# Half of the z projection moved into the RMSNorm stage of a hybrid SSD and stick-breaking layer, with its weights loaded ahead of x

## The diff under test

The z weights' first half is loaded right after the first x tile's transfer is issued, and x tiles from the third on wait for its first part; the first block of xbc weights is loaded later, behind hT[4]. Stage A computes the 16 z units of that half, one per tile of x (two at tiles 3 and 4), and nine xbc projections move to the last three tiles and behind them. Stage B has half of the z units, and each stores 512 columns by itself. The time-step chain stands behind the silu of its iteration, and two of its copies go to ScalarE. In the attention stretch the first chunk's preparation of the decay rows (`pre_`) goes to the end of its list, `ssdn` is loaded last, the masks of phase 1 are placed ahead of the sums, and the projection pieces at a phase switch move from the first group to the second.

```diff
-    def load_w(segs, src=None):
+    def load_w(segs, src=None, r=()):
...
-    B_szd = [Buf() for _ in range(NT)]
+    B_szd = [[Buf(), Buf()] for _ in range(NT)]
...
-    zst = [sb("zst%d" % i, [128, 1024], BF16) for i in range(2)]
-    B_zst = [[Buf(), Buf()] for _ in range(2)]
+    zst = [sb("zst%d" % i, [128, 512], BF16) for i in range(4)]
+    B_zst = [Buf() for _ in range(4)]
+    zn = [0]
+    zlate = []
...
-    def a_load(t):
-        K.dma("sp", xbuf[t % NXB], x_d[t * 128:(t + 1) * 128, :], w=[B_xbuf[t % NXB]])
+    def a_load(t, r=()):
+        K.dma("sp", xbuf[t % NXB], x_d[t * 128:(t + 1) * 128, :], r=list(r), w=[B_xbuf[t % NXB]])
...
-    def z_unit(u):
-        t, hf = u // 2, u % 2
-        bank = 6 + hf
-        proj_tok(wz, [B_wz[hf]], hf * 512, 512, t, ps[bank][:], bank)
-        zs, bz = zst[t % 2], B_zst[t % 2]
-        K.op("act", lambda e: e.activation(out=zs[:, hf * 512:(hf + 1) * 512], in_=ps[bank][:], func=AF.Silu),
-             r=[B_ps[bank]], w=[bz[hf]])
-        if hf == 1:
-            K.dma("sp", sz_dr[t * 128:(t + 1) * 128, :], zs[:], r=bz, w=[B_szd[t]])
+    def z_mm(t, hf):
+        k_ = zn[0] % 4
+        bank = 6 + zn[0] % 2
+        zn[0] += 1
+        proj_tok(wz, [B_wz[hf]] if hf else [B_wz0a, B_wz[0]], hf * 512, 512, t, ps[bank][:], bank)
+        zlate.append((t, hf, k_, bank))
+
+    def z_out():
+        while zlate:
+            t, hf, k_, bank = zlate.pop(0)
+            K.op("act", lambda e, k_=k_, bank=bank: e.activation(out=zst[k_][:], in_=ps[bank][:], func=AF.Silu),
+                 r=[B_ps[bank]], w=[B_zst[k_]])
+            K.dma("sp", sz_dr[t * 128:(t + 1) * 128, hf * 512:(hf + 1) * 512], zst[k_][:], r=[B_zst[k_]], w=[B_szd[t][hf]])
+
+    def z_unit(t, hf):
+        z_mm(t, hf)
+        z_out()
...
+    def dt_soft2():
...
     K.op("pool", lambda e: e.memset(mhalf[:], -0.5), w=[B_mhalf])
     a_load(0)
     K.dma("pool", cb[:], cst_d, w=[B_cb])
+    K.dma("pool", wz[:, 0:4, 0:512], w_in_v[:, 0:4, 0:512], w=[B_wz0a])
+    K.dma("pool", wz[:, 4:8, 0:512], w_in_v[:, 4:8, 0:512], w=[B_wz[0]])
     K.dma("sp", npre[:], npre_d, w=[B_npre])
     a_load(1)
-    a_load(2)
+    a_load(2, [B_wz0a])
...
-    xw_blk[0] = load_w([(C_XBC, 512)])
...
+    zt = list(range(NT))
+    first9 = [(b, g) for g in range(3) for b in range(3)]
...
             if t + 1 + NXB < NT:
                 a_load(t + 1 + NXB)
+        z_out()
         if t >= 0:
             a_evac(t)
         if t == 11:
             K.dma("pool", wz[:, :, 1024:1040], w_in_v[:, :, C_DT:C_DT + 16], r=[B_hT[8]], w=[B_wz[2]])
             xw_blk[1] = load_w([(C_XBC + 512, 512)])
-            for hf in range(2):
-                K.dma("pool", wz[:, :, hf * 512:(hf + 1) * 512], w_in_v[:, :, hf * 512:(hf + 1) * 512], w=[B_wz[hf]])
-        if t >= 4 and t % 4 < 3:
-            proj_g(t % 4, t // 4 - 1, "dve")
+            K.dma("pool", wz[:, :, 512:1024], w_in_v[:, :, 512:1024], w=[B_wz[1]])
+        if t == 4:
+            xw_blk[0] = load_w([(C_XBC, 512)], r=[B_hT[4]])
+        for _ in range(2 if 3 <= t < 5 else 1 if t >= 5 else 0):
+            z_mm(zt.pop(0), 0)
+        for _ in range(2 if t >= 13 else 0):
+            proj_g(*first9.pop(0), "dve")
+    z_out()
...
+    while first9:
+        proj_g(*first9.pop(0), "act")
     for cbk in range(3):
         proj_g(cbk, 3, "dve" if cbk == 0 else "act")
+        if cbk == 0:
+            while zt:
+                z_unit(zt.pop(0), 0)
...
+        if i == 3:
+            dt_soft2()
...
         if 3 <= nb < 12:
-            z_units(1)
             proj_g(nb, 2, "act")
             proj_g(nb, 3, "act")
             z_units(1)
         if i == 0:
             dt_proj()
-            z_units(2)
-        elif i == 2:
-            dt_soft()
-        elif i == 3:
-            dt_cum()
-        elif i == 4:
-            dt_rows()
+            z_units(1)
         elif i == 7:
             item_load(0)
             item_load(1)
@@ -725,8 +744,14 @@
             if i == 10:
                 item_load(2)
                 item_load(3)
-            z_units(6)
+            z_units(3)
         silu(i)
+        if i == 2:
+            dt_soft()
+        elif i == 4:
+            dt_cum()
+        elif i == 5:
+            dt_rows()
...
-    K.dma("sp", ssdn[:], ssdn_d, w=[B_ssdn])
...
-            sp_ = [[], [], []] + pre_ + sp_
+            sp_ = [[], [], [], [], [], [], [], [(scores,)], [(mscf,)], [(xwf,)], [(yinit, 0)], [(state, 0)], [(statea, 0)],
+                   [(state, 1), (yinit, 1)], [(statea, 1)], [(nextload,)]] + pre_
...
+    K.dma("sp", ssdn[:], ssdn_d, w=[B_ssdn])
...
+    def masks():
+        for T in late:
+            T["age"] += 1
+        while late and late[0]["age"] >= 2 - late[0]["ph"]:
+            mask(late.pop(0))
...
-            if first:
-                bg_step(grp[0]["hp"], 4 * 512)
+            if prv_[0]["idx"] == 0 and not prv_[0]["u"]:
+                bg_step(grp[0]["hp"], 5 * 512)
+            elif first:
+                pass
...
+            masks()
             for T in grp:
                 sums(T)
             prep_cum(grp[0], True)
-            for T in grp:
-                prep_qk(T)
+            prep_qk(grp[0])
+            if first:
+                bg_step(grp[0]["hp"], 512)
+            prep_qk(grp[1])
             prep_cum(grp[1], False)
...
-        for T in late:
-            T["age"] += 1
-        while late and late[0]["age"] >= 2 - late[0]["ph"]:
-            mask(late.pop(0))
+        if ph == 0:
...
+        if ph == 0:
+            masks()
```

More of the change, by code:

```diff
@@ L271, in load_w @@
             if si == 0:
-                o = K.dma("pool", wst[i][:, :, off:off + n], srcv[:, :, c0:c0 + n], w=B_wst[i])
+                o = K.dma("pool", wst[i][:, :, off:off + n], srcv[:, :, c0:c0 + n], r=list(r), w=B_wst[i])
             else:
@@ L479, in build @@
     B_wz = [Buf(), Buf(), Buf()]
+    B_wz0a = Buf()
     xraw = [sb("xraw%d" % i, [128, 3 + L]) for i in range(3)]
@@ L629, in dt_cum @@
              r=[B_ps[7]], w=[B_exa])
-        K.op("dve", lambda e: e.tensor_copy(out=dts[:, 0, :, :].rearrange("p t h -> p (t h)"), in_=ps[6][:, 0:256]),
-             r=[B_ps[6]], w=[B_cs, B_dts])
+        copy_op("act", dts[:, 0, :, :].rearrange("p t h -> p (t h)"), ps[6][:, 0:256], [B_ps[6]], [B_cs, B_dts])
     def dt_rows():
@@ L641, in dt_rows @@
                 identity=CF(CI_ID)), r=[B_cs, B_cf], w=[B_ps[6]])
-        K.op("dve", lambda e: e.tensor_copy(out=csT, in_=ps[6][:, 0:256].rearrange("p (k l) -> p k l", k=2)),
-             r=[B_ps[6]], w=[B_csT] + B_xbuf)
+        copy_op("act", csT, ps[6][:, 0:256].rearrange("p (k l) -> p k l", k=2), [B_ps[6]], [B_csT] + B_xbuf)
         K.dma("sp", cs_dr.rearrange("(k p) l -> p k l", k=2), csT, r=[B_csT], w=[B_csd])
@@ L680, in build @@
     K.dma("sp", bgate[:], bgate_d, w=[B_bgate])
+    while first9:
+        proj_g(*first9.pop(0), "act")
     for cbk in range(3):
         proj_g(cbk, 3, "dve" if cbk == 0 else "act")
+        if cbk == 0:
+            while zt:
+                z_unit(zt.pop(0), 0)
     if upto == "A":
         return finish([dump_bf("hT", hT[:], [128, 8, L], B_hT)])
-    zq = list(range(32))
+    zq = [(t, 1) for t in range(NT)]
     def z_units(n):
@@ L690, in z_units @@
             if zq:
-                z_unit(zq.pop(0))
+                z_unit(*zq.pop(0))
     ident(0)
@@ L793, in load_chunk @@
         K.dma("sp", btk[k_][:], bt_dr[rows, :], r=[B_btd[b][half] for b in range(2)], w=[B_btk[k_]])
-        K.dma("sp", sz[k_][:], sz_dr[rows, :], r=[B_szd[c]], w=[B_sz[k_]])
+        K.dma("sp", sz[k_][:], sz_dr[rows, :], r=B_szd[c], w=[B_sz[k_]])
     def heads(ap):
```

## What the kernel has to compute

```python
h = rmsnorm(x, norm_pre)
proj = einsum('bld,de->ble', h, w_in)          # 8720 columns
z_ssd, xbc, dt_raw, q, k, v, z_sb, gates = split(proj)
xbc = silu(causal_conv4(xbc) + conv_b)         # 1536 channels
xs, bm, cm = split(xbc)
dt = softplus(dt_raw + dt_bias); a = -exp(a_log)
y = ssd_scan(xs, dt, a, bm, cm, d_skip)
y = gated_group_rmsnorm(y, z_ssd, ssd_norm, 2) # y * silu(z), then RMSNorm
y_ssd = y @ w_ssd_proj
o = stick_breaking(q, k, v)                    # 16 heads of 64, causal
y_sb = (o * silu(z_sb)) @ w_sb_proj
merged = sigmoid(g_ssd) * y_ssd + sigmoid(g_sb) * y_sb
return x + rmsnorm(merged @ w_out, norm_post)
```

## Where the time went without the edit

| | before |
|---|---|
| median of 3 runs | 1405.3 us (1401.11 to 1406.82) |
| the profiled execution, its time | 1403.68 us |
| its span, slowest core (core 3) | 1402.1 us |
| spans of the 8 cores | 1386.0 to 1402.1 us |
| busy, share of the span | PE 90%, ACT 62%, DVE 59%, POOL 8% |
| DMA engines busy in 0-20, 20-40, 40-60 us | 0.91, 1.00, 0.75 |
| last projection of stage A ends, convolution starts | 68.9 us |
| last projection of stage B ends | 191.7 us |
| the engines pass the fence | 246.3 us |
| PE busy in 20-40, 40-60, 60-80 us | 11.28, 14.45, 15.01 us |

### Profiler output for the unedited kernel

The page is one execution under the profiler, slowest core; times in us unless marked ns, Lnnn a source line. Parts: engine busy times, 40 slices in busy tenths (PEclk is TensorE's granted clock), DMA queues, the critical chain, the costliest instruction groups (busy, mean ns, idle before and its releaser), DMA issues.

```text
span 1402.1 us, 22893 instructions; the slowest of 8 cores (1386.0 to 1402.1 us)
## 1 busy us (share of the span) xinstructions
PE 1267.5 (90%) x7236; PEld 524.2 (37%) x7236; DVE 825.6 (59%) x1386; ACT 864.3 (62%) x1081; POOL 107.3 (8%) x187
## 2 busy tenths in 40 slices
PE   2798989799999999999999999998789899999997
PEld 1344445333333333334333334332224344444443
DVE  2576862567866876786687687577551122233256
ACT  6466642687887887788788788778863221221222
POOL 2200000000000001000000000000001000010022
PEclk9999999899999999999999999998889999999999
DMA  9841673522332314141231211216009911172263
GB/s 232 147 87 50 101 133 76 102 67 47 63 53 49 64 37 79 34 82 37 43 70 37 67 35 48 51 40 118 17 16 170 235 17 16 15 85 21 97 233 151
DMA packets 117636, 109.35 MB, mean 78 GB/s; under 512 B 67984, under 2 KB 96016, under 8 KB 117520
## 3 DMA queue, kind: packets, MB, share of 16 engines
q1 hardware_dynamic: 65376, 83.51, 21.7%
q0 software_dynamic: 52144, 24.38, 16.3%
HBM read 103.81 MB, written 28.44 MB: 94 GB/s over the span
## 4 chain that ended last, share of the span: by engine, by line
PE 65%; ACT 12%; issue 8%; DMA 7%; DVE 7%; SPq 1%; DVEq 0%; POOL 0%; ACTq 0%; POOLq 0%
PE ps L311 15%; PE ps L1036 9%; PE ps L1024 7%; PE ps L1042 6%; ACT spF L1076 6%; PE ps L1097 5%; PE ps L317 4%; PE ps L396 4%; PE ps L1269 4%; PE ps L1243 4%; PE ps L1238 4%; DMA wst<-w_in 3%; ACT spD L1076 2%; DVE Ssum L1061 2%; PE ps L377 2%
## 5 line engine op out<-in xcount | busy, mean ns | idle before, releaser
L1076 ACT ACTIVATE wtb<-ps 128x1024 bf16<-128x1024 f32 (+2 forms) x320 | 283.8, 896 | 125.0 <-PE ps L1024 92.3
L311 PE MATMUL ps<-hT,wst 128*128 128x512 bf16 x1152 | 264.0, 384 | 16.6 <-DMA yn_feat<-ynst 4.6
L1024 PE MATMUL ps<-qT,kT 64*128 64x512 bf16 (+3 forms) x1280 | 208.8, 359 | 29.4 <-ACT spF L1076 11.8
L1076 ACT ACTIVATE spF<-ps 128x1024 bf16<-128x1024 f32 x192 | 182.9, 1029 | 9.4 <-PE ps L1024 9.2
L311 PEld LDWEIGHTS ps<-hT,wst 128*128 128x128 bf16 x1152 | 112.8, 99 | 155.9 <-issue 26.6
L396 PE MATMUL ps<-hT,wst 128*128 128x512 bf16 x512 | 154.4, 383 | 0.0
L1252 ACT ACTIVATE gs<-ps,bgate 128x512 f32<-128x512 f32 x64 | 43.9, 687 | 171.5 <-PE ps L311 140.3
L1042 PE MATMUL ps<-Ssum,cb 128*128 128x512 bf16 (+2 forms) x512 | 143.6, 363 | 0.0
L1255 DVE TENSOR_TENSOR tt<-ps,gs 128x512 f32<-128x512 f32 x64 | 44.1, 691 | 157.6 <-ACT gs L1252 157.6
L1024 PEld LDWEIGHTS ps<-qT,kT 64*128 64x128 bf16 x1280 | 54.3, 94 | 187.7 <-issue 183.4
L1061 DVE TENSOR_TENSOR Ssum<-Ssum,spF 128x1024 bf16<-128x1024 bf16 x168 | 115.5, 687 | 11.9 <-DVE Ssum L1061 5.7
(11 more groups left out here) (123 smaller groups left out, 1494.3 us busy)
## 6 DMA issues: line engine op xcount, KB each, us to landing
seg<-cs_rows SPq DMA_DIRECT2D x32, 512.0 KB, 5.2
wst<-w_in POOLq DMA_DIRECT2D x32, 256.0 KB, 7.2
wst<-w_in POOLq DMA_DIRECT2D x5, 1024.0 KB, 12.3
region<-x SPq DMA_DIRECT2D x8, 512.0 KB, 12.1
xmore<-x SPq DMA_DIRECT2D x8, 512.0 KB, 13.6
sz_rows<-zst SPq DMA_DIRECT2D x16, 256.0 KB, 3.0
xs_rows<-xst SPq DMA_DIRECT2D x16, 256.0 KB, 3.3
xsc<-xs_rows SPq DMA_DIRECT2D x16, 256.0 KB, 4.0
```

Source lines behind the costliest of these rows:

```text
L311: K.op("pe", lambda e, c=c: e.matmul(ps[bank][:], lhsT=wt[:, c, coff:coff + 128], rhs=hT[:, c, g * 512:(g + 1) * 512], start=(c == 0), sto ...
L1024: K.op("pe", lambda e, a_=a_, pr=pr: e.matmul(ps[b0 + a_][:, q0:512], lhsT=kT[par][pr, c * 128:(c + 1) * 128], rhs=qT[par][pr, qs:qs + nq] ...
L1076: K.op("act", lambda e: e.activation(out=dst, in_=psall[:, b0:b0 + 2, q0:512], func=fn), r=[B_ps[b0], B_ps[b0 + 1]], w=[bd])
```

## Expected

Up to the fence a sequence of limits was taken to bound the kernel, TensorE in the conv iterations. Net 19 us there, 4 us after and 3 us at the switches sum to 26 us: 1379 us, predicted 1380 us, range 1361 to 1398.

## Measured

Change in run time: -3.0%.

The changed kernel takes 1361.68 us (median of 4 runs), the kernel before 1403.2 us (median of 4 on the same chip); the ratio is 0.970, 95% interval 0.9667 to 0.9734. Measured once more later on, the ratio was 0.971 (0.9677 to 0.974). The profiled execution took 1360.86 us, its span is 1359.3 us on core 2.

The account below looks back on a forecast made before the run.

Parts of the forecast that it names:

- up to the fence: Everything before the fence at 246.3 us: 40 us saved, 20 us back in the first stage, net about 19 us.
- At the switches I count 3 us: Sixteen phase switches of attention: projection columns fill TensorE's 17.8 us wait for wtb but leave their old place; 3 us gained.
- The saving of 40 us behind the first stage: Conv iterations, tail and time-step chain before the fence: fewer z units and the moved chain save 40 us in sum.
- nine z units: Nine conv iterations, paced by TensorE: one z unit of 1.73 us less in each, 15.6 us saved.
- the time-step chain: Chain moved behind silu: two stretches of about 6 us go largely off TensorE, about 5 us saved.
- the tail: Tail before the fence: six z units dropped (10.4 us) and most of an 8.62 us hold-up by a z store.
- the 8.62 us behind a store of z: In the tail, a store of z holds up the z units for 8.62 us; most of it was to go.
- The cost of the first stage: First stage: more ScalarE work per x tile, 2 MB more DMA, nine products moved; end 69 to about 89 us, 20 us lost.
- Behind the fence: After the fence, the 10.29 us row load no longer stands in front of VectorE's queue: 4 us gained.
- The rival: Weights starve ScalarE, products bunch on one bank, first stage ends near 105 us, switches lose 0.5 us each: 1412 us; slower 0.06.

## Looking back

### Why the forecast was right in direction and too small in size

Forecast were 1380 us (1361 to 1398) from 1405.3 us; measured were 1361.68 us. The time lies in the range, at its lower edge, and the gain is 41.5 us instead of about 25. The largest cause had been given the smallest term. In the two profiles the terms are, forecast and measured: up to the fence 19 and 10.0 us, behind it up to the first attention output 4 and 6.1 us, in the attention loop 3 and 28.6 us, behind the last output 0 and -1.9 us. That the sum still fell into the range is luck: an error of 26 us in the loop was offset by one of 9 us ahead of it.

**The main cause** is the order of work in the attention loop. Between the first and the last attention output the slowest core took 748.4 us before and 719.8 us after, 28.6 of the 42.8 us of the two spans, with TensorE's busy time nearly unchanged (690.9 and 689.5 us). The kernel before with only the two edits of this loop, masks ahead of the running sums and projection products at the second group of a phase, took 1369.36 us where the unchanged one took 1396.38 us, ratio 0.9801 (0.9776 to 0.9826), its stretch 719.7 us. The changed kernel with only these two undone took 1387.12 us, ratio 0.9928, its stretch 749.2 us.

**"At the switches I count 3 us" was the step that failed.** Twice:
- It was held that the projection products, moved to where TensorE waits 17.8 us over the whole run for exponentials, would leave a hole nearly as large where they had been. They left almost none: the wait for softplus tiles grew from 20.8 to 21.5 us in all, while the wait for exponentials fell from 16.7 to 1.1 us. At the second group ScalarE is loading the tables of exp for 1.28 us, and the products placed there, which use none of the banks it is to read, run meanwhile. At the first group hardly any wait appeared; that TensorE was less far ahead of ScalarE there is the reading of these waits, and was not tried. With the products back in their old place, and all else changed, 16.7 us of wait return and the stretch is 13.4 us longer.
- The masks were not in the sum at all, though the profile had TensorE waiting 10.6 us for masked tiles in the stretch. VectorE works its list in order, and a mask of 0.29 us stood behind sums of 0.69 us each; with the masks first, no wait of TensorE for a sum appears. That ACT and DVE are strictly first in, first out is also what the Trainium skill says in "Perfetto Trace Analysis", section "Tensor Engine Instruction (MATMUL, LD_WEIGHTS)"; the timeline shows it. With the masks behind the sums again the stretch is 21.4 us longer, and TensorE waits 18.1 us for them, more than before the change.

**The saving of 40 us behind the first stage was right on the slowest cores**: from the start of the convolution to the fence it is 176.8 us before and 137.7 us after, 39.1 us less (34.8 us as a mean of the eight cores). Of these, 22.3 us lie in the loop over the channel blocks (69.5 to 191.7 against 98.6 to 198.5 us; forecast 15.6 for nine z units and 5 for the time-step chain) and 16.8 us in the tail (54.6 to 37.8 us; forecast 19), where six z units and the 8.62 us behind a store of z are gone. The two terms of the tail came out otherwise, though: of those 8.62 us TensorE had waited only 3.4 us, since it ran products for the rest, and its busy time on z units fell by 12.8 us instead of 10.4, with the clock granted before at 0.79 from 192 to 200 us and 0.86 from 210 to 222.6 us, and at 1.00 over the tail after. TensorE still sets the pace of the loop, now at 9.5 us a block, as forecast. For the time-step chain 5 us had been put down: the two stretches in which the chain of waits leaves TensorE there, 6.4 and 6.2 us before, are 3.9 and 3.7 us after, and TensorE's own waits for silu in the loop fell from 5.8 to 3.2 us, of which 2.2 us stand at the start of the loop. No run had that edit alone.

**The cost of the first stage was mis-sized**, 20 us in the forecast, 29.1 us measured (26.6 us as a mean of the eight cores). The forecast went by ScalarE's work per tile of x, so that part of the z units would run in TensorE's idle time. In sum none did: up to the start of the convolution TensorE is busy 63.4 instead of 35.0 us and idle 35.2 instead of 34.5 us, and on all eight cores its idle time is 33.6 to 36.5 us before and 31.7 to 37.8 us after. ScalarE's pace itself was right: from the turn of the sixth tile, 41.6 us, to that of the fourteenth, 64.5 us, the z units start 2.9 us apart. But ahead of them the first four z units stand together on TensorE from 31.6 to 41.3 us, with 5.82 us for the first sixteen products and 3.47 us for the next sixteen, and behind the last tile's transposes, at 70.8 us, another 27.8 us of projections follow. How the 9 us divide between start and end was not tried. The hold of x behind the z weights, which looks like the reason in the chain (12.95 us at its head), is not: without it the kernel takes 1361.79 us beside 1363.15 us with it.

So the z units that were only moved into this stage gave nothing by themselves: what they took off behind it they added here. Up to the fence TensorE is busy 195.2 us before and 191.3 us after, and idle 51.0 and 45.0 us: those 6.0 us of idle time and 3.9 us of busy time, at a mean granted clock of 0.97 and 0.99, are the 10.0 us that were gained there.

**Behind the fence** 4 us were forecast from no longer queuing VectorE's work behind the decay rows; 6.1 us were measured on the slowest cores and 3.2 us as a mean of the eight, some of it belonging to the first phase switch. The kernel before has TensorE waiting 5.1 us for a v copy there on its slowest core, and 0 to 3.8 us on the others; after, no core waits for it. The gain is thus partly that of the slow cores alone.

**The rival** of a starved first stage (end near 105 us) and switches that lose 0.5 us each came half true in its first part (98.6 us) and not at all in its second: the switches gained. Its 1412 us do not follow from its terms either: 36 us for the first stage and 8 us for sixteen switches, less the 40 us saved, make about 1409 us, and 1405 us with the 4 us behind the fence.

### What to carry to other kernels

A small wait that comes back at every turn of a loop was worth more here than a rearranged start: sum each wait of TensorE over the stretch, and ask of each what stands ahead of the awaited instruction on its engine. When filler work is moved, ask at both places which engine is ahead: the hole left behind cost 0.7 us here and the hole filled had cost 15.6 us, and a table load of another engine is a known hole to be filled. When work moves into a stage that another engine paces, do not count it as hidden: add up the busy time of the engine that does it, and take off only the idle time that it will really fill, at the start and at the end of the stage as well as at its pace.

### What had not been expected

- Two edits that each remove a wait of their own overlapped: 21.4 and 13.4 us when undone singly, 29.4 us when undone together. With only the projection pieces moved, the wait for late masks rose from 10.6 to 18.1 us; why that wait feeds on the other's place was not followed further.
- Sixteen z products at 31.6 us took 5.82 us and the next sixteen 3.47 us, though the granted clock was 1.00 in both; the weight loads of the first ones start 0.43 us apart, while the next sixteen take 0.22 us each. TensorE had been busy 4.9 of the 31.4 us before. The kernel before has the same at its first projection product of this stage, 3.15 us against 1.90 us for the next, at 30.5 us. No run tells what made the first ones slow.
- Moving 16 z units into the first stage left TensorE's idle time there as it was, 34.5 and 35.2 us. The hold that looked like the reason, x waiting behind the z weights, was none: without it the first z product starts 1.7 us earlier and the convolution 0.7 us, as means of the eight cores, and the time is the same.
